# The first expert's rows gathered and turned in halves, its products ahead of the second expert's, and 0.5 MB more of weights asked for ahead

**Profile.** One profiled execution on the slowest core, in us unless ns is written; L12 is line 12 of the kernel. 1 busy time (PEld: TensorE's weight loads), 2 busy tenths in 40 slices (PEclk: granted clock), 3 DMA queues, 4 the chain that ended last, 5 costly groups with the idle time before them and its releaser, 6 DMA issues.

```text
span 2049.5 us, 25452 instructions
## 1 busy us (share of the span) xinstructions
PE 1776.7 (87%) x10036; PEld 1146.8 (56%) x10036; DVE 992.4 (48%) x1469; ACT 750.9 (37%) x1321; POOL 15.3 (1%) x34
## 2 busy tenths in 40 slices
PE   9999999999999999999999977766776676667667
PEld 7888888888888888888888432211221122122222
DVE  5454454555444544566564564334433443344357
ACT  5444444344444444354443422222222222122221
POOL 0000000000000000000000000000000000000000
PEclk9999999999999999999999987777777778777788
DMA  7656655455556555467677999999999999999998
GB/s 246 195 175 189 202 175 183 146 185 190 190 182 194 178 185 175 154 193 235 226 280 289 382 432 431 429 432 433 431 431 432 432 432 432 431 431 432 432 425 355
DMA packets 131012, 615.04 MB, mean 300 GB/s; under 512 B 13108, under 2 KB 13780, under 8 KB 116720
## 3 DMA queue, kind: packets, MB, share of 16 engines
q1 hardware_dynamic: 130208, 611.68, 77.4%
q0 software_dynamic: 720, 2.18, 0.6%
HBM read 609.55 MB, written 2.36 MB: 299 GB/s over the span
## 4 chain that ended last, share of the span: by engine, by line
PE 61%; DMA 25%; issue 10%; DVE 2%; DVEq 0%; ACT 0%; POOL 0%; POOLq 0%; SPq 0%
DMA W<-in_w_expert_up_dram 24%; PE PS L605 14%; PE PS L607 14%; PE PS L606 14%; PE PS L1220 11%; PE PS L1197 2%; DMA W<-in_w_expert_down_dram 1%; PE PS L1262 1%; PE PS L1153 1%; PE PS L986 1%; PE PS L1352 0%; PE PS L1333 0%; DVE ZACC L2270 0%; PE PS L1076 0%; PE PS L963 0%
## 5 line engine op out<-in xcount | busy, mean ns | idle before, releaser
L582 DVE TENSOR_TENSOR WL<-RAW,WH 128x1024 fp32r<-128x1024 f32 x384 | 457.4, 1221 | 402.8 <-ACT WH L578 401.2
L578 ACT ACTIVATE WH<-RAW 128x1024 fp32r<-128x1024 f32 x384 | 394.3, 1058 | 257.7 <-PE PS L607 203.8
L605 PE MATMUL PS<-WH,XH 128*128 128x512 f32 x1216 | 479.9, 395 | 0.1
L607 PE MATMUL PS<-WH,XL 128*128 128x512 f32 x1216 | 474.1, 390 | 0.0
L606 PE MATMUL PS<-WL,XH 128*128 128x512 f32 x1216 | 473.3, 389 | 0.0
L1220 PE MATMUL PS<-W,XE 128*32 128x512 f32 x1728 | 246.2, 734 | 116.3 <-DMA W<-in_w_expert_up_dram 116.3
L605 PEld LDWEIGHTS PS<-WH,XH 128*128 128x128 f32 x1216 | 228.3, 188 | 49.8 <-issue 1.9
L607 PEld LDWEIGHTS PS<-WH,XL 128*128 128x128 f32 x1216 | 228.2, 188 | 48.5
L606 PEld LDWEIGHTS PS<-WL,XH 128*128 128x128 f32 x1216 | 228.5, 188 | 45.6
L1220 PEld LDWEIGHTS PS<-W,XE 128*32 128x32 f32 x1728 | 62.2, 132 | 320.5 <-issue 208.0
L2221 DVE TENSOR_TENSOR GSUM_H<-PS,GB 32x512 f32<-32x512 f32 x31 | 21.0, 678 | 365.5 <-ACT UB L1674 365.5
(11 more groups left out here) (333 smaller groups left out, 1516.6 us busy)
## 6 DMA issues: line engine op xcount, KB each, us to landing
RAW<-in_w_in_dram SPq DMA_DIRECT2D x304, 512.0 KB, 4.5
W<-in_w_expert_down_dram SPq DMA_DIRECT2D x28, 4096.0 KB, 28.9
W<-in_w_expert_gate_dram SPq DMA_DIRECT2D x27, 4096.0 KB, 34.8
W<-in_w_expert_up_dram SPq DMA_DIRECT2D x27, 4096.0 KB, 19.8
RAW<-in_w_branch_ret_dram SPq DMA_DIRECT2D x32, 512.0 KB, 5.3
RAW<-in_w_out_dram SPq DMA_DIRECT2D x32, 512.0 KB, 5.4
W<-in_w_expert_down_dram SPq DMA_DIRECT2D x7, 2048.0 KB, 29.2
W<-in_w_expert_gate_dram SPq DMA_DIRECT2D x7, 2048.0 KB, 10.2
```

Of the source, the lines that this page charges most:

```text
L578: act.activation(WH[:, i % RING], RAW[:, i % RING], ACT.Copy).then_inc(hi_done, 1)
L582: dve.tensor_tensor(WL[:, i % RING], RAW[:, i % RING], WH[:, i % RING].bitcast(F32), ALU.subtract).then_inc(lo_done, 1)
L605: pe.matmul(PS[:, bank + t], hs, wh, start=first and j == 0, stop=False)
L607: mm = pe.matmul(PS[:, bank + t], ls, wh, start=False, stop=end)
```

**Old kernel.**

- time, median of 3 runs: 2053.16 us (2053.13 to 2053.44)
- profiled execution: its own time, its span: 2051.63 us, 2049.5 us
- granted TensorE clock, mean: 0.907 of full speed
- PE (TensorE matmul) busy: 1776.7 us (87%)
- DVE (VectorE), ACT (ScalarE) busy: 992.4 us (48%), 750.9 us (37%)
- GB/s in the 40 equal slices of the span, slices 21 to 24: 280, 289, 382, 432
- GB/s in slices 25 to 40: 431, 429, 432, 433, 431, 431, 432, 432, 432, 432, 431, 432, 432, 432, 425, 355
- chain of work that ended last: PE 61%, DMA 25%, issue 10%
- of it, the transfer into `W` from the up weights: 24%

**Task.**

```python
D_MODEL, SEQ, TOP_K, EXPERT_HIDDEN = 2048, 256, 2, 512
N_EXPERT_GROUPS, EXPERTS_PER_GROUP = 4, 8          # 32 experts

x = layer_norm(ALPHA * x + mixer_sublayer(x, ...), ln1_scale, ln1_bias)

def hierarchical_moe(h, ...):
    g_logits = xf @ w_group_router + b_group_router
    g_sel = argmax(g_logits)                       # one group of experts
    top_vals, top_idx = top_k(e_logits of g_sel, TOP_K)
    weights = p_group * softmax(top_vals)
    ...
    def expert_block(xb, e):                       # the rows of expert e
        hid = silu(xb @ w_gate[e]) * (xb @ w_up[e])    # 2048 -> 512, twice
        return hid @ w_down[e]                         # 512 -> 2048
    ...                                            # times row weights, summed per token

x = layer_norm(ALPHA * x + hierarchical_moe(x, ...), ln2_scale, ln2_bias)
```

**Patch.** Expert 0's gathering is split into two halves of two channel groups each, written to two banks, and each half is copied and turned by itself. Its scaled blocks are made by VectorE (channels 0, 1, 4, 5) and ScalarE (the others). The calls of `gate_up` are now expert 0 kind 0, expert 0 kind 1, expert 1 kind 0, expert 1 kind 1, with expert 1's gathering between the first two and its turning inside the second; the small products `place_rows` and `count_rows` move from around expert 0's turning into its first `gate_up`. A buffer `W12` (0.5 MB) takes two more parts of block (1, 1), and half of block (0, 2) is asked for two tiles before the mixer's end. The wait for block (1, 2) counts one call of `gate_up` more. Expert 0's odd sums get rows of their own (`GB0`, `UB0`), and the first LayerNorm's statistics of the two token tiles are combined behind both.

```diff
     W11 = at("W11", 44, [2 * HID])
+    W12 = at("W12", 20, [2 * HID])
+    GB0 = at("GB0", 0, [HID])
+    UB0 = at("UB0", 2, [HID])
...
+    FIRST_BANKS = (XE_BANK, Y_BANK)
...
+    def odd_rows(item):
+
+        return (GB0, UB0) if isinstance(item, int) and item == 0 else (GB, UB)
...
         load_apart(0, 0, 4)
+        second = [half_rows(w, 1, 1) for w in (gate_w, up_w)]
+        sp.dma_start(W12[:], second[0][:, 2 * HID:4 * HID]).then_inc(part_landed, 16)
+
+        def load_slots(c, s0, s1):
+
+            cols = slice(s0 * KT * CH, s1 * KT * CH)
+            q = place(0, 2) % PAIRS
+            sp.dma_start(W[q][:, c, cols], half_rows((gate_w, up_w)[c], 2, 0)[:, cols]).then_inc(
+                w_landed[q][c] if s1 == RING else ring_landed[c], 16)
+
+        sp.wait_ge(tile_used, T4 - 2 + RING)
+        for c in range(2):
+            load_slots(c, 0, 2)
...
         sp.wait_ge(tile_used, T4 - 1 + RING)
         load_apart(0, 4, 7)
         load_apart(1, 0, 3)
@@ -763,9 +787,8 @@
         load_apart(0, 7, 8)
         load_apart(1, 3, 4)
         for c in range(2):
-            load_block(0, 2, 2, c)
+            load_slots(c, 2, RING)
         sp.wait_ge(lo_done, T4 + RING)
-        second = [half_rows(w, 1, 1) for w in (gate_w, up_w)]
         sp.dma_start(W11[:], second[0][:, 0:2 * HID]).then_inc(part_landed, 16)
...
                 sp.wait_ge(gu_used, GU + 2)
             at_p = slice(2 * part * HID, (2 * part + 2) * HID)
-            if part < 3:
-                sp.dma_start(W[q][:, 0, at_p], second[0][:, (2 * part + 2) * HID:(2 * part + 4) * HID]).then_inc(
-                    (part_landed, part_landed, w_landed[q][0])[part], 16)
+            if part < 2:
+                sp.dma_start(W[q][:, 0, at_p], second[0][:, (2 * part + 4) * HID:(2 * part + 6) * HID]).then_inc(
+                    (part_landed, w_landed[q][0])[part], 16)
             sp.dma_start(W[q][:, 1, at_p], second[1][:, at_p]).then_inc(
                 w_landed[q][1] if part == 3 else part_landed, 16)
-        sp.wait_ge(gu_used, 2 * GU)
+        sp.wait_ge(gu_used, 2 * GU + 2)
         for c in range(2):
             load_block(1, 2, 2, c)
         load_down(1, 1)
...
+        def gather_first():
+
+            pe.wait_ge(sel_ready, TOK)
+            pe.wait_ge(z_norm, TOK)
+            for f in range(2):
+                for t in range(TOK):
+                    channels = ZN[:, t].rearrange("p (c m k) -> p m c k", c=P, m=QD)
+                    for m in range(QD):
+                        mm = pe.matmul(PS[m * ROWS:(m + 1) * ROWS, FIRST_BANKS[f], 0:2 * P]
+                                       .rearrange("p (c k) -> p c k", c=P), SEL[:, t],
+                                       channels[:, m, :, 2 * f:2 * f + 2], start=t == 0, stop=t == TOK - 1)
+                mm.then_inc((half_gathered, gathered)[f], 1)
+
+        def turn_first(f):
+
+            pe.wait_ge((half_stored, xg_stored)[f], 1)
+            for k in (2 * f, 2 * f + 1):
+                mm = pe.transpose(PS[:, FIRST_BANKS[f], k * P:(k + 1) * P],
+                                  XG0[:].rearrange("p (c k) -> p k c", c=P)[:, k], rid)
+            mm.then_inc((half_turned, xe_turned)[f], 1)
...
-        def gate_up(item, k4, q, rows, more=False, gathered_between=None, last=False):
+        def gate_up(item, k4, q, rows, more=False, turned_between=None, last=False):
...
+                if isinstance(item, int) and item == 2 and q == 0:
+                    pe.wait_ge(ring_landed[m], 16)
...
+                if by_place and item == 0:
+                    if j == 2:
+                        turn_first(1)
+                    pe.wait_ge(*((xe_low, j - 2 * (j // 4) + 1) if j % 4 < 2 else (xe_high, j - 1 - 2 * (j // 4))))
+                elif by_place and j < KQ - 1:
+                    pe.wait_ge(xe_first, j + 1)
                 elif by_place:
                     pe.wait_ge(xe_stored, item * QS + 1)
...
-                        w, at_j = (W11, j) if j < 2 else (w, j - 2)
+                        w, at_j = (W11, j) if j < 2 else (W12, j - 2) if j < 4 else (w, j - 4)
...
-                if gathered_between is not None and j % 2 and j < KQ - 1:
+                if by_place and item == 0 and j % 2 and j < KQ - 1:
                     mm.then_inc(gu_part, 1)
                     if j == 3:
-                        gather(gathered_between)
-                    elif j == 5:
-                        turn_rows(gathered_between)
+                        place_rows()
+                        count_rows()
+                if turned_between is not None and j == 3:
+                    turn_rows(turned_between)
...
-        gather(0)
-        place_rows()
-        turn_rows(0)
-        count_rows()
-        pe.wait_ge(sel_ready, 2 * TOK)
-        gate_up(0, 0, 0, take(0), gathered_between=1)
+        gather_first()
+        turn_first(0)
+        gate_up(0, 0, 0, take(0))
+        gather(1)
+        gate_up(0, 0, 1, take(0), turned_between=1)
         gate_up(1, 1, 0, take(1))
-        gate_up(0, 0, 1, take(0))
         gather(2)
         gate_up(1, 1, 1, take(1))
         turn_hidden(0)
...
-            act.wait_ge(gu_used, item * GU + 2 * GU + (2 if isinstance(item, int) and item == 0 else 0))
-            act.activation(GB[0:ROWS], PS[2 * ROWS:3 * ROWS, gu_bank(item)], ACT.Copy)
-            act.activation(UB[0:ROWS], PS[3 * ROWS:4 * ROWS, gu_bank(item)], ACT.Copy).then_inc(odd_copied, 1)
+            act.wait_ge(gu_used, item * GU + 2 * GU)
+            gb, ub = odd_rows(item)
+            act.activation(gb[0:ROWS], PS[2 * ROWS:3 * ROWS, gu_bank(item)], ACT.Copy)
+            act.activation(ub[0:ROWS], PS[3 * ROWS:4 * ROWS, gu_bank(item)], ACT.Copy).then_inc(odd_copied, 1)
...
+        def first_scaled():
+
+            act.wait_ge(xe_turned, 1)
+            for at_k in (2, 3, 6, 7, 10, 11, 14, 15, 8, 9, 12, 13):
+                if at_k == KQ:
+                    act.wait_ge(xe_low, QD)
+                c0 = at_k % 4 * P + at_k // 4 * ROWS
+                last = act.activation(XE[:, 0, at_k], PS[:, FIRST_BANKS[at_k % 4 // 2], c0:c0 + ROWS], ACT.Identity,
+                                      bias=LSB[:, 1, at_k:at_k + 1], scale=LSB[:, 0, at_k:at_k + 1])
+                if at_k < KQ:
+                    last.then_inc(xe_high, 1)
+            last.then_inc(xe_stored, QS)
...
-        rows_copy(0)
-        rows_scaled(0, 0)
+        for f in range(2):
+            act.wait_ge((half_gathered, gathered)[f], 1)
+            act.activation(XG0[:].rearrange("p (c k) -> p c k", c=P)[:, :, 2 * f:2 * f + 2],
+                           PS[:, FIRST_BANKS[f], 0:2 * P].rearrange("p (c k) -> p c k", c=P),
+                           ACT.Copy).then_inc((half_stored, xg_stored)[f], 1)
+        first_scaled()
         rows_copy(1)
         rows_scaled(1, 1)
         odd_copy(0)
...
             dve.bn_stats(BS1[:, t, 3], Z[:, t, 3 * CH:D])
-            dve.drain()
+        dve.drain()
+        for t in range(TOK):
             dve.bn_aggr(MV1[:, t], BS1[:, t].rearrange("p j s -> p (j s)"))
...
+        dve.wait_ge(half_turned, 1)
+        for at_k in (0, 1, 4, 5):
+            c0 = at_k % 4 * P + at_k // 4 * ROWS
+            dve.tensor_scalar(XE[:, 0, at_k], PS[:, XE_BANK, c0:c0 + ROWS], LSB[:, 0, at_k:at_k + 1],
+                              LSB[:, 1, at_k:at_k + 1], ALU.mult, ALU.add).then_inc(xe_low, 1)
```

More of the change, by code:

```diff
@@ L525, in build @@
     members, ranked, xe_first = sem("members"), sem("ranked"), sem("xe_first")
+    half_gathered, half_stored, half_turned = sem("half_gathered"), sem("half_stored"), sem("half_turned")
+    xe_low, xe_high = sem("xe_low"), sem("xe_high")
+    ring_landed = [sem(f"ring_landed{c}") for c in range(2)]
     w_landed = [[sem(f"w_landed{q}_{c}") for c in range(2)] for q in range(PAIRS)]
@@ L1187, in gate_up @@
                 odd = j % 2
-                if by_place and j < KQ - 1:
-                    pe.wait_ge(xe_first, item * (KQ - 1) + j + 1)
+                if by_place and item == 0:
[4 more added lines that the diff above has]
+                    pe.wait_ge(xe_first, j + 1)
                 elif by_place:
@@ L1682, in rows_copy @@
             act.activation(xg(item)[:], PS[:, xe_bank(item)], ACT.Copy).then_inc(xg_stored, 1)
+        def first_scaled():
[9 more added lines that the diff above has]
+            last.then_inc(xe_stored, QS)
         def rows_scaled(item, buf):
-            first = isinstance(item, int) and item < 2
+            first = isinstance(item, int) and item == 1
             act.wait_ge(xe_turned, item + 1)
@@ L2220, in hidden @@
             dve.wait_ge(odd_copied, item + 1)
-            dve.tensor_tensor(GSUM_H[0:ROWS], PS[0:ROWS, gu_bank(item)], GB[0:ROWS], ALU.add)
-            dve.tensor_tensor(USUM_H[0:ROWS], PS[ROWS:2 * ROWS, gu_bank(item)], UB[0:ROWS],
+            gb, ub = odd_rows(item)
+            dve.tensor_tensor(GSUM_H[0:ROWS], PS[0:ROWS, gu_bank(item)], gb[0:ROWS], ALU.add)
```

(1 more changed line is left out.)

**After the run.** About level: a run takes 0.19% more time than it did.

The changed kernel takes 2056.43 us (median of 20 runs, 2054.18 to 2057.62), the kernel before, timed beside it, 2052.56 us (20 runs, 2049.79 to 2054.08). The ratio is 1.0019, with a 95% interval of 1.0013 to 1.0026: slower by about 3.9 us (2.7 to 5.3). The profiled execution took 2056.92 us; this is 5.3 us over the profiled one of before, but single runs of either kernel spread over 3 to 4 us, so the medians are the measure.

The account below looks back on a forecast made before the run. From about 1137 us the stream of expert weights, one queue at 390 to 430 GB/s, was taken to bind. Early gains become idle time and the late request for block (1, 2) adds 3.7 to 2053.2: 2056.9 us, range 2053.3 to 2058.2.

Parts of the forecast that it names:

- the early requests and the halves gain stream, but the gain is not kept: Expert weight stream from 1128 us: up to 3 us could be won, but both early gains become idle time.
- the hole at 1128 us: Gap in the weight stream, filled by asking sooner for half of block (0, 2) and W12: worth about 1.6 us.
- the dip at 1149 us: Stream dip while expert 0 waits to be multiplied: 1.2 us lost, shortened by a first product an estimated 1.2 us sooner.
- when the third set ends: Products ahead of block (1, 2): 15.5 us from about 1146.0 us, so its request leaves near 1161.3 us, 4.1 us later.
- how long a request takes to bring bytes: Block (1, 2) after its request: queue empty near 1157 us, first bytes 3.4 to 4.2 us later than before.
- the delay goes through to the end undiminished: Saturated stream behind the request at 1165.77 us: the delay reaches the end, 2053.2 + 3.7 = 2056.9 us.
- The other side: Third set ends soon enough that (1, 2) follows without a gap and filled holes count: 2051 us; no separate chance given.

**Why the prediction was right.**

**The outcome and its cause.** The prediction was 3.7 us slower, and 3.9 us was measured (2.7 to 5.3). The main cause is one request that leaves too late. The second half of the kernel is a stream of weights at 431 GB/s with the DMA share at 1.00 until near the end, so its end moves with what this stream loses. The request in question is for 4 MB of gate and up weights, the second half of expert 2's, called block (1, 2). It goes into the buffer of expert 1's first weights and waits until TensorE has multiplied them. The change moved these products from the second to the third set of products (a set is one call of `gate_up`), and the request from 1157.19 to 1162.28 us. The stream moved 466 GB/s from 1158 to 1161 us before, and 14 GB/s after. In the kernel before, with nothing changed but this request (one set of products later, 1160.89 us), the time rose by 2.5 us, and with two sets later (1166.11 us) by 7.3 us. In the changed kernel, with expert 1's first products reading another buffer so that the request could leave at 1153.06 us, and with TensorE's order and stalls as changed, the time fell to that of before (ratio 0.9998, interval 0.9989 to 1.0007). With the order of the sets alone put back, it was 1.0006 of before (0.9997 to 1.0016).

**Step: the early requests and the halves gain stream, but the gain is not kept.** Right, with sizes that differ. The prediction had 1.6 us for the hole at 1128 us. Filled (426 GB/s instead of 145), it was worth 2.0 us, and 1.5 us more came from 1131 to 1137 us; by 1146 us the stream was 1.5 MB ahead, 3.5 us. The prediction had the dip at 1149 us shortened as well, because the first product starts sooner. That did not come: with the queue fed earlier the stream ran dry earlier, at 1146 to 1149 us (139 GB/s instead of 386), and over 1146 to 1158 us the changed kernel lost 2.3 us (some of it at a full DMA share and a lower rate, 306 GB/s from 1152 to 1155 us, which no run here explains). The remaining 1.2 us went when the queue was empty from about 1157.5 us, near the 1157 that was forecast. The first half of block (0, 2) (the first half of expert 2's gate and up weights), asked for early in the kernel before and with nothing else changed, filled the same hole (401 GB/s), emptied the queue at 1146 us (36 GB/s), and gave no change that can be measured (ratio 1.0001, 0.9992 to 1.0010). Even without the late request the gain was not kept: the changed kernel freed of it gave back 2.1 us of 3.8 from 1146 to 1158 us and 1.3 us more up to 1170 us, where the request for expert 1's down weights waits for the fourth set of products and leaves at 1167.15 us.

**Step: when the third set ends.** The forecast summed three sets, a gathering, a turning, the small products and a stall to 15.5 us from a first product at 1146.0 us. That is 1161.5 us; the prediction wrote 1161.3, a slip of 0.2. The first product came at 1146.10 us and the request at 1162.28 us, 16.2 us later. The three sets took 11.4 us instead of 10.9, of which the first, cut up by waits, took 4.1; the small products took 1.45 us (1.3 were allowed), and the second half's turning with the wait for ScalarE held TensorE back for 1.0 us (0.8 were allowed for all stalls). Splitting the gathering won 1.3 us at the first product, and 2.9 us were lost between it and the fourth set, which began 1.65 us later than before (1163.75 against 1162.10 us).

**Step: how long a request takes to bring bytes.** The prediction had the first bytes 3.4 to 4.2 us later than the 1159.2 us of before, which is 1.3 to 2.1 us behind its request. In the changed kernel the first half microsecond with traffic is 1163.0 to 1163.5 us (344 GB/s); 131 and 197 GB/s follow in the next two, and the stream is full from 1165 us. Counted by bytes, it resumes at 1163.8 us, 1.5 us behind the request, as was reckoned with. So the late request was not made up for here: by the prediction's own sum the stream was 4.6 us late (1163.8 against 1159.2), and 4.7 us by the windows, where 3.7 were forecast. The interval of the measured time, 2.7 to 5.3 us, holds both; that it came within 0.2 us of the forecast was in part luck. The Trainium skill, in "DMA: Bandwidth & Descriptors", section "Specifications", gives about 0.6 us to the first byte for transfers issued by the sync engine. In windows of 0.1 us the first traffic is counted from 1163.2 us, 0.9 us behind the start of the issue and 0.6 us behind its end, so this trace is near that figure, and shows that full rate comes later.

**Step: the delay goes through to the end undiminished.** Right, as far as it can be read. The stream was behind by 3.1 us at 1170 us with the request one set later, by 4.7 us in the changed kernel, and by 8.4 us with the request two sets later; summed in windows of 5 us it was still 2.9, 4.1 and 7.9 us behind at 2020 us, and the medians rose by 2.5, 3.9 and 7.3 us. What single executions add comes behind the stream: the kernel with the early request alone was only 0.3 us behind at 2020 us, yet its profiled execution was 2.1 us longer than that of before. Its granted clock was 0.50 from 2020 to 2026 us, where the kernel before had 0.60 and 0.83 in these two windows of 3 us; that this is the reason was not tested.

**The other side.** That the third set might end early enough for the queue not to run dry, with 2051 us, did not happen. Nor did the filled holes count when this hole was gone: with the request leaving at 1153.06 us the kernel took 2052.36 us, 0.9998 of before. The interval (down to 0.9989) does not quite exclude a gain of the size that was named.

**What to carry to other kernels.**

In a kernel whose second half is a saturated stream, list for each buffer the instruction that frees it, and the time at which what was asked for before runs out; a new order of products is judged by the latest of these releases and not by when the first product starts. A transfer asked for earlier is worth something only if every later request can move up as well: here 3.5 us of stream won ahead were lost around the next waits for a buffer, 2.3 us from 1146 to 1158 us and the rest at the wait behind it. A request that left 2.0 us ahead of the end of the queue (1157.19 against 1159.2 us) had only half a microsecond to spare, because the stream resumed 1.5 us behind a request: 3.7 us later it left the stream 3.1 us behind and cost 2.5 us, and 8.9 us later 8.4 us behind and 7.3 us.

**What was not expected of the hardware.**

The weights came from memory at 431 to 432 GB/s over hundreds of microseconds (830 us at 431 GB/s in both kernels), with single windows of 3 us above it (466, with 410 in the next). The Trainium skill, in "DMA: Bandwidth & Descriptors", section "Where 436 GB/s comes from", puts the ceiling of the fabric at 435 GB/s and says that for transfers between HBM and SBUF the HBM side binds, at about 358 GB/s for each core, a stack's rate divided by two. In this case the measurement decides: the stream ran near the first figure and over the second, with one core in use.

Secondly, TensorE's granted clock falls to about half of full speed (1.2 of 2.4 GHz) soon after the experts begin: 0.53 from 1191 to 1194 us in the kernel before and 0.50 from 1194 to 1200 us in the changed one, behind a stretch at full clock in which the engine was busy for 10.74 of 11 us (before) and 9.90 of 11 us (changed), 1180 to 1191 us. Over 1190 to 1206 us both streams still move 430 GB/s, so this fall costs the transfers nothing.
